# Weight stream of a decoder layer on eight cores: two tiles to a transfer of 1 MB, in HBM in order of use

## The chip, the cores and the metric

The kernel runs on all 8 NeuronCores of one Trainium2 chip. Every core computes 64 of the 512 output rows and reads all weights itself; the cores do not talk to each other. The metric is the device time of the slowest core in microseconds. Before the change it was 308.46 us, the median of 3 runs (307.56 to 308.99).

## The reference, cut to what matters

One decoder layer and a final norm, all in float32, with 512 tokens, D_MODEL 1024 and D_FF 2816. `c` is a vector of 1024 that modulates both halves of the layer.

```
mod = silu(c) @ w_mod + b_mod                    # 1024 x 6144
shift_m, scale_m, gate_m, shift_f, scale_f, gate_f = split(mod, 6)
h = modulate(rms_norm(x, g_mix), shift_m, scale_m)
q, k, v, u, vs, gate_a, gate_s = split(h @ w_in) # 1024 x 4608
y_attn = moba_attention(q, k, v) @ w_attn_br
y_sgu = spatial_gating(gelu(u), gelu(vs), ...) @ w_sgu_br
x = x + gate_m * ((sigmoid(gate_a)*y_attn + sigmoid(gate_s)*y_sgu) @ w_out)
h = modulate(rms_norm(x, g_ffn), shift_f, scale_f)
act, lin = split(causal_dwconv(h @ w_up), 2)     # 1024 x 5632
x = x + gate_f * ((silu(act) * lin) @ w_down)    # 2816 x 1024
return rms_norm(x, g_final)
```

## The kernel before, in words

All large weights pass through one ring in SBUF, `ring`, with 32 slots of 128 x 1024 float32 (512 KB each). A slot holds either a *mod* block, 128 outputs of w_mod with their 1024 inputs along the free axis, or a *tile*, eight blocks of 128 x 128 of another weight matrix. There are 48 mod blocks and 118 tiles, 166 places in all, some 87 MB. They lie in two HBM tensors, `w_modT` and `tiles`.

The list `STREAM` writes the order of the places out by hand: for each of the 8 chunks of x two mod blocks (scale and shift) and one k/v tile; then 20 more mod blocks; then 12 pairs of a tile and a mod block (four q tiles, four vs tiles, four u tiles, places 44 to 67); then the remaining 98 tiles (16 gate tiles, 8 of the branches, 8 of w_out, 44 of w_up, 22 of w_down). `PLACE` gives the place of each.

SP issues every copy (`load`, the `dma_start` at line 222). From place 32 on it first waits until the former content of the slot is used: `mod_used`, counted by DVE, or `tile_done`, counted by PE. Each slot has a semaphore `landed`; a consumer waits for its own place in `wait_landed`. Ahead of the ring SP issues c, x in four copies of 512 KB (`load_x`, line 214) and the per-channel columns; before the first q tile it issues the arrays of the spatial gate and the mask (lines 232 and 233), which have short rows.

The consumers, each in a fixed order of its own:

- DVE sums a mod block with `c_act` in one instruction of 1.2 us (line 367, in `sum_mods`). It takes two blocks per chunk of x during the k/v stage, then 24 in a row, then copies v out of PSUM (line 411), then takes eight more.
- PE runs the k/v stage over all 512 tokens (lines 600 and 604), the q tiles, then the vs tiles (lines 618 and 619), which need the banks that the copies of v free. After that nearly everything is `dense` (line 562), with 66 or 64 rows of tokens moving: u, gates (with attention between them), branches, w_out, w_up in 11 groups of four tiles, and w_down in 8 column chunks of 22 blocks.
- ACT and DVE follow each w_up group with the convolution, and each w_down chunk with the residual; ACT and POOL finish with the norm, and SP stores the result at the end.

The change touches `SLOTS`, `wait_landed`, `tile_at`, `load_x`, `load`, the loop that calls it, and `sum_mods`, and on the host the layout of the inputs.

Of the kernel before, what the change touches and what calls it, by code (L numbers as in the profile page):

```python
# [5 lines left out]
P = 128  # L6
CORES = 8
D_MODEL, SEQ, HEADS, HEAD_DIM = 1024, 512, 8, 64
# [4 lines left out]
KC = D_MODEL // P  # L13
# [14 lines left out]
TILE = 2 * N  # L28
BLOCKS = TILE // P
T_KV = 0  # L30
T_Q = T_KV + KC
# [6 lines left out]
UP_GROUPS = FC // 2  # L38
T_DOWN = T_UP + 2 * FC
TILES = T_DOWN + KC * FC // BLOCKS  # L40
SLOTS = 32


SHIFT_M, SCALE_M, GATE_M, SHIFT_F, SCALE_F, GATE_F = (KC * n for n in range(6))
MODS = [at + k for k in range(KC) for at in (SCALE_M, SHIFT_M)]
MODS += [at + k for at in (GATE_M, SCALE_F, SHIFT_F, GATE_F) for k in range(KC)]


EARLY_MODS, MIXED_TILES = 20, 12
STREAM = []  # L50
# [3 lines left out]
for n in range(MIXED_TILES):  # L54
    STREAM += [("tile", T_Q + n), ("mod", 2 * KC + EARLY_MODS + n)]
STREAM += [("tile", t) for t in range(T_Q + MIXED_TILES, TILES)]
assert len(STREAM) == TILES + len(MODS) and len(MODS) == 6 * KC
PLACE = {what: n for n, what in enumerate(STREAM)}

UP_BANKS = (0, 1, 6, 7)  # L60
# [15 lines left out]
ACT = mybir.ActivationFunctionType  # L76


def decoder_slice(nc, xT, cols_in, c_in, w_modT, tiles, w_near, w_far, keep_near, keep_far, b_tok, mask_in, out):
    with ExitStack() as ctx:  # L80
        def sem(name):
            return ctx.enter_context(nc.semaphore(name))

        def sb(name, shape):
            return ctx.enter_context(nc.sbuf_tensor(name, shape, F32))

        ring = sb("ring", [P, SLOTS, TILE])
        h = sb("h", [P, KC, SEQ])
        kT = sb("kT", [P, WC, SEQ])
        v = sb("v", [P, TT, WIDTH])  # L90
# [9 lines left out]
        mod = sb("mod", [P, 6 * KC])  # L100
# [38 lines left out]
        x_landed = [sem(f"x_landed{n}") for n in range(4)]  # L139
        sgu_landed = sem("sgu_landed")  # L140
        mask_landed = sem("mask_landed")
        landed = [sem(f"landed{n}") for n in range(SLOTS)]
        out_landed = sem("out_landed")
# [3 lines left out]
        tile_done = sem("tile_done")  # L147
        mod_used = sem("mod_used")
# [46 lines left out]
        out_ready = sem("out_ready")  # L195

        def wait_landed(engine, what):
            place = PLACE[what]
            engine.wait_ge(landed[place % SLOTS], 16 * (place // SLOTS + 1))

        def wait_tiles(engine, t):

            engine.wait_ge(tile_done, t)

        def tile_at(t):
            return ring[:, PLACE["tile", t] % SLOTS]

        block = ctx.enter_context(nc.Block())

        @block.sync  # L210
        def _(sp):
            def load_x(n):
                chunks = slice(n * KC // 4, (n + 1) * KC // 4)
                sp.dma_start(h[:, chunks], xT.rearrange("(c p) t -> p c t", p=P)[:, chunks]).then_inc(x_landed[n], 16)  # L214

            def load(place):
                kind, n = STREAM[place]
                if place >= SLOTS:
                    of, m = STREAM[place - SLOTS]
                    sp.wait_ge(mod_used if of == "mod" else tile_done, m + 1)  # L220
                source = w_modT[MODS[n]] if kind == "mod" else tiles[n]
                sp.dma_start(ring[:, place % SLOTS], source).then_inc(landed[place % SLOTS], 16)  # L222

            sp.dma_start(c_act[:1], c_in).then_inc(c_landed, 16)
            for n in range(4):
                load_x(n)
            sp.dma_start(cols[:], cols_in).then_inc(cols_landed, 16)  # L227
            for place in range(len(STREAM)):
                if place == PLACE["tile", T_Q]:
                    for to, of in ((spatial[:, 0], w_near), (spatial[:LATER, 1], w_far), (keep[:, 0], keep_near),  # L230
                                   (keep[:LATER, 1], keep_far), (bias[:], b_tok)):
                        sp.dma_start(to, of).then_inc(sgu_landed, 16)
                    sp.dma_start(mask[:], mask_in).then_inc(mask_landed, 16)
                load(place)
            for n in range(2):
                part = slice(n * WC, (n + 1) * WC)
                sp.wait_ge(out_ready, n + 1)
                sp.dma_start(out[:, part], final[:, part]).then_inc(out_landed, 16)
            sp.wait_ge(out_landed, 32)
# [112 lines left out]
        def _(dve):  # L352
            order = [0]
# [9 lines left out]
            def sum_mods(count):  # L363
                for i in range(summed[0], summed[0] + count):
                    wait_landed(dve, ("mod", i))
                    w = ring[:, PLACE["mod", i] % SLOTS]
                    dve.tensor_tensor_reduce(w, w, c_act[:], 1.0, 0.0, ALU.mult, ALU.add, mod_sum[:, MODS[i]:MODS[i] + 1]) \  # L367
                        .then_inc(mod_used, 1)
                summed[0] += count
# [10 lines left out]
            def early_mod(k):  # L380
                sum_mods(2)
                add_bias(SHIFT_M + k, 1)
                then(add_bias(SCALE_M + k, 1))
                find_gain(0, SCALE_M, C_GMIX, k, 1).then_inc(mod_ready, 1)
# [16 lines left out]
            for k in range(KC):  # L401
                dve.tensor_tensor(h[:, k], h[:, k], rstd[:], ALU.mult).then_inc(normed, 1)  # L402
                if k + 1 < KC:
                    early_mod(k + 1)
            sum_mods(24)
            for n in range(TT):
                if n < TT - 1:
                    dve.wait_ge(kv_done, WC + n + 1)
                else:
                    wait_tiles(dve, T_Q)  # L410
                dve.tensor_copy(v[:, n], bank[4 + n][:]).then_inc(v_ready, 1)  # L411
            sum_mods(4)

            dve.wait_ge(sgu_landed, 16 * 5)
# [142 lines left out]
        def _(pe):  # L557
# [7 lines left out]
            def dense(to, t, first, blocks, moving):  # L565

                for b in range(blocks):
                    at = slice((first + b) * P, (first + b + 1) * P)
                    ins = halves(to, tile_at(t)[:, at], moving(b), b == 0, b == blocks - 1)
                return ins  # L570
# [23 lines left out]
            for k in range(KC):  # L594
                t = T_KV + k
                pe.wait_ge(h_ready, k + 1)
                wait_landed(pe, ("tile", t))
                w = tile_at(t)
                for c in range(WC):
                    ins = pe.matmul(bank[c][:], w[:, c * P:(c + 1) * P], h[:, k], start=k == 0, stop=k == KC - 1)  # L600
                    if k == KC - 1:
                        ins.then_inc(kv_done, 1)
                for n in range(TT):
                    ins = pe.matmul(bank[4 + n][:], h[:, k, n * P:(n + 1) * P], w[:, N:], start=k == 0, stop=k == KC - 1)  # L604
                    if k == KC - 1 and n < TT - 1:
                        ins.then_inc(kv_done, 1)
                ins.then_inc(tile_done, 1)

            pe.wait_ge(k_ready, 3)
            for c in range(WC):  # L610
                wait_landed(pe, ("tile", T_Q + c))
                dense(turned(2)[:, c], T_Q + c, 0, BLOCKS, own_h).then_inc(tile_done, 1)
            pe.wait_ge(v_ready, 2)
            for j in range(KC // 2):
                wait_landed(pe, ("tile", T_VS + j))
                for half in range(2):
                    k, w = 2 * j + half, tile_at(T_VS + j)[:, half * N:(half + 1) * N]
                    pe.matmul(bank[4][:], h[:, k, :P], w, start=k == 0, stop=k == KC - 1)  # L618
                    ins = pe.matmul(bank[5][:LATER], h[:, k, P:WINDOW], w, start=k == 0, stop=k == KC - 1)  # L619
                ins.then_inc(tile_done, 1)  # L620
# [198 lines left out]
```

## Time and profile before

| | |
|---|---|
| median of 3 runs | 308.46 us (307.56 to 308.99) |
| the profiled execution | 309.68 us |
| its span on the slowest core (core 1) | 308.0 us |
| spans of all cores | 302.9 to 308.0 us |
| PE matmul busy, PE weight loads busy | 227.5 us (74%), 164.2 us (53%) |
| DVE, ACT, POOL busy | 127.6, 59.9, 5.3 us |
| DMA | 26129 packets, 90.78 MB, mean 295 GB/s |

The span runs from the first to the last instruction of a core; the time of the execution holds a little more around it. A busy share is an average over stages that have different limits. The page cuts the span into 40 equal slices: a digit is a busy share in tenths, PEclk is the granted clock of TensorE in tenths, and the last row gives the bytes that the core's 16 DMA engines moved. In lists of waits and in timelines, the name behind an arrow is what ended the idle time; "issue" means that the profile shows nothing the engine waited for.

### The profile page before, as it was taken

Reading aid. Unit: us, or ns where it says so; the run is one execution under the profiler, and the core shown is the slowest. Engines: PE = TensorE matmul, PEld = TensorE weight load, DVE = VectorE, ACT = ScalarE, POOL = GpSimd, SP = SyncE. Lnnn points to the kernel's source line nnn. Section 1 sums busy time; section 2 is a strip of 40 time slices with the busy share of each in tenths; the row PEclk is TensorE's granted clock in tenths of the full one; section 3 lists DMA queues with packets and bytes.
Section 4 is the critical chain, followed back from the end, with each engine's and each line's share of the span. In section 5 each row is a group of like instructions: output and inputs, shape, how many; then the busy total and the mean of one; then the engine's idle time right before and its main releaser. Section 6 shows DMA issues by size and latency. Waiting matters only on the chain.

```text
span 308.0 us, 8255 instructions; the slowest of 8 cores (302.9 to 308.0 us)
## 1 busy us (share of the span) xinstructions
PE 227.5 (74%) x3736; PEld 164.2 (53%) x3736; DVE 127.6 (41%) x330; ACT 59.9 (19%) x141; POOL 5.3 (2%) x16
## 2 busy tenths in 40 slices
PE   4229999999406699978887867585967556769794
PEld 1004444444105422666757867585966456669793
DVE  1799767587643736544403121422222332220012
ACT  2622121102000200153303201213213111140000
POOL 0100000000000000000000000000000000001110
PEclk9999999999955579999979798897869999978999
DMA  6999999999999999999999999999999999993001
GB/s 146 313 334 316 352 330 315 335 346 328 298 341 314 325 341 342 337 312 314 329 322 340 337 302 331 326 341 333 332 318 312 330 326 337 330 317 144 9 4 34
DMA packets 26129, 90.78 MB, mean 295 GB/s; under 512 B 3052, under 2 KB 3564, under 8 KB 26095
## 3 DMA queue, kind: packets, MB, share of 16 engines
q1 hardware_dynamic: 26095, 90.26, 89.5%
q8 instruction: 29, 0.48, 0.6%
q14 instruction: 5, 0.04, 0.0%
HBM read 89.99 MB, written 0.26 MB: 293 GB/s over the span
## 4 chain that ended last, share of the span: by engine, by line
PE 42%; DMA 27%; issue 13%; SPq 13%; DVE 4%; ACT 0%; DVEq 0%
PE bank L562 36%; DMA ring<-w_modT 21%; SPq L222 12%; DMA ring<-tiles 6%; DVE ring L367 2%; PE bank L712 1%; PE bank L627 1%; PE bank L580 1%; PE bank L642 1%; SPq L214 1%; PE bank L654 1%; PE bank L653 1%; DVE h L505 0%; SPq L227 0%; DVE h L501 0%
## 5 line engine op out<-in xcount | busy, mean ns | idle before, releaser
L562 PE MATMUL bank<-h,ring 128*64 128x66 f32 x2176 | 81.3, 240 | 44.4 <-issue 25.8
L562 PEld LDWEIGHTS bank<-h,ring 128*64 128x64 f32 x2176 | 77.2, 154 | 51.8 <-issue 46.4
L367 DVE CUSTOM_DVE_ANT_0 ring<-ring,c_act 128x1024 f32<-128x1024 f32 x48 | 58.5, 1224 | 39.5 <-DMA ring<-w_modT 39.5
L521 DVE SCALAR_TENSOR_TENSOR conv<-bank,cols,conv 128x64 f32<-128x64 f32 x88 | 18.9, 277 | 54.5 <-ACT conv L329 54.1
L600 PE MATMUL bank<-h,ring 128*128 128x512 f32 x64 | 30.4, 620 | 5.9 <-ACT h L273 5.9
L562 PE MATMUL bank<-glu,ring 128*64 128x64 f32 x704 | 25.2, 237 | 5.2 <-issue 5.2
L604 PE MATMUL bank<-ring,h 128*128 128x512 f32 x64 | 28.8, 592 | 0.0
L562 PEld LDWEIGHTS bank<-glu,ring 128*64 128x64 f32 x704 | 24.0, 152 | 5.9 <-issue 5.5
L329 ACT ACTIVATE conv<-bank,cols 128x64 f32<-128x64 f32 x44 | 14.2, 403 | 56.2 <-PE bank L562 56.2
L600 PEld LDWEIGHTS bank<-h,ring 128*128 128x128 f32 x64 | 12.7, 201 | 23.2 <-issue 23.2
L604 PEld LDWEIGHTS bank<-ring,h 128*128 128x128 f32 x64 | 12.2, 190 | 15.3 <-issue 15.3
L546 DVE SCALAR_TENSOR_TENSOR own<-bank,mod,own 128x64 f32<-128x64 f32 x8 | 2.3, 284 | 26.4 <-PE bank L562 26.4
L562 PE MATMUL bank<-merged,ring 128*64 128x66 f32 x256 | 10.0, 245 | 4.2 <-issue 3.7
L618 PE MATMUL bank<-ring,h 128*128 128x512 f32 x16 | 10.9, 769 | 2.3 <-DVE v L411 2.3
L273 ACT ACTIVATE h<-h,mod,gain 128x512 f32<-128x512 f32 x8 | 6.5, 813 | 30.1 <-DVE h L402 30.1
L562 PEld LDWEIGHTS bank<-merged,ring 128*64 128x64 f32 x256 | 9.5, 159 | 4.6 <-issue 3.9
L444 DVE CUSTOM_DVE_ANT_0 probs<-bank,mask 66x512 f32<-66x512 f32 x8 | 5.3, 683 | 15.2 <-PE bank L580 15.2
L619 PE MATMUL bank<-ring,h 128*64 128x512 f32 x16 | 9.6, 685 | 0.0
L254 POOL TENSOR_SCALAR final<-own,cols 128x64 f32<-128x64 f32 x8 | 3.5, 443 | 286.5 <-DVE own L546 286.5
L562 PE MATMUL bank<-u,ring 128*64 128x66 f32 x128 | 6.4, 262 | 1.9 <-issue 1.9
L618 PEld LDWEIGHTS bank<-ring,h 128*128 128x128 f32 x16 | 2.8, 218 | 9.0 <-issue 6.5
L294 ACT COPY probsT<-bank 128x264 f32<-128x264 f32 x8 | 2.7, 381 | 23.9 <-PE bank L580 23.9
(96 smaller groups left out, 154.3 us busy)
## 6 DMA issues: line engine op xcount, KB each, us to landing
ring<-tiles SPq DMA_DIRECT2D x118, 512.0 KB, 19.2
ring<-w_modT SPq DMA_DIRECT2D x48, 512.0 KB, 19.8
h<-xT SPq DMA_DIRECT2D x4, 512.0 KB, 7.9
spatial<-w_near SPq DMA_DIRECT2D x1, 264.0 KB, 14.4
out<-final SPq DMA_DIRECT2D x2, 128.0 KB, 1.8
spatial<-w_far SPq DMA_DIRECT2D x1, 132.0 KB, 11.5
bias<-b_tok SPq DMA_DIRECT2D x1, 132.0 KB, 15.5
mask<-causal_mask SPq DMA_DIRECT2D x1, 132.0 KB
```

The lines of the kernel that those rows point to most:

```text
L222: sp.dma_start(ring[:, place % SLOTS], source).then_inc(landed[place % SLOTS], 16)
L254: pool.tensor_scalar(final[:, c], own[:, c, HALO:], cols[:, C_GFINAL + c:C_GFINAL + c + 1], None, ALU.mult) \
L273: act.activation(h[:, k], h[:, k], ACT.Identity, scale=gain[:, 0, k:k + 1], bias=mod[:, SHIFT_M + k:SHIFT_M + k + 1]).then_inc(h_ready, 1)
L329: act.activation(conv[:, g % 3, j], turned(UP_BANKS[g % 4])[:, j, HALO:], ACT.Identity, scale=cols[:, C_WCONV + 2 * 2 * FC + at:C_WCONV + ...
L367: dve.tensor_tensor_reduce(w, w, c_act[:], 1.0, 0.0, ALU.mult, ALU.add, mod_sum[:, MODS[i]:MODS[i] + 1]) \
L444: dve.tensor_tensor_reduce(probs[:, e], bank[e][:ROWS], mask[:], -1.0, -MASKED, ALU.add, ALU.min, small[:ROWS, 8 + e:9 + e]).then_inc(scor ...
L521: ins = dve.scalar_tensor_tensor(out=conv[:, g % 3, j], in0=turned(UP_BANKS[g % 4])[:, j, tap:tap + OWN], scalar=cols[:, at:at + 1], in1=c ...
L562: ins = pe.matmul(to[at], w[:, at], moving, start=first, stop=last)
L600: ins = pe.matmul(bank[c][:], w[:, c * P:(c + 1) * P], h[:, k], start=k == 0, stop=k == KC - 1)
L604: ins = pe.matmul(bank[4 + n][:], h[:, k, n * P:(n + 1) * P], w[:, N:], start=k == 0, stop=k == KC - 1)
L618: pe.matmul(bank[4][:], h[:, k, :P], w, start=k == 0, stop=k == KC - 1)
L619: ins = pe.matmul(bank[5][:LATER], h[:, k, P:WINDOW], w, start=k == 0, stop=k == KC - 1)
```

## The change

Two consecutive places of `STREAM` form one ring entry. The ring has 16 entries of 128 x 2048 float32 (1 MB) in place of 32 slots of 512 KB; its size in SBUF is the same. On the host the mod blocks and tiles are put into one tensor, `stream`, in the order of `STREAM`, each pair interleaved by partition, so that a partition's 8 KB of an entry are contiguous in HBM; the copy of an entry has 128 rows of 8 KB. An entry has one semaphore: both of its places are waited for together, and it is reissued after both of its former contents are used. x is laid out by partitions as well, so that each of its four copies has rows of 4 KB in place of two of 2 KB.

```diff
-SLOTS = 32
+PAIR = 2
+SLOTS = 16
...
-        ring = sb("ring", [P, SLOTS, TILE])
+        ring = sb("ring", [P, SLOTS, PAIR * TILE])
...
         def wait_landed(engine, what):
+            entry = PLACE[what] // PAIR
+            engine.wait_ge(landed[entry % SLOTS], 16 * (entry // SLOTS + 1))
...
+        def lies_at(what):
             place = PLACE[what]
-            engine.wait_ge(landed[place % SLOTS], 16 * (place // SLOTS + 1))
...
+            return ring[:, place // PAIR % SLOTS, place % PAIR * TILE:(place % PAIR + 1) * TILE]
...
         def tile_at(t):
-            return ring[:, PLACE["tile", t] % SLOTS]
+            return lies_at(("tile", t))
...
-                sp.dma_start(h[:, chunks], xT.rearrange("(c p) t -> p c t", p=P)[:, chunks]).then_inc(x_landed[n], 16)
-
-            def load(place):
-                kind, n = STREAM[place]
-                if place >= SLOTS:
-                    of, m = STREAM[place - SLOTS]
-                    sp.wait_ge(mod_used if of == "mod" else tile_done, m + 1)
-                source = w_modT[MODS[n]] if kind == "mod" else tiles[n]
-                sp.dma_start(ring[:, place % SLOTS], source).then_inc(landed[place % SLOTS], 16)
+                sp.dma_start(h[:, chunks], xT[:, chunks]).then_inc(x_landed[n], 16)
+
+            def load(entry):
+                if entry >= SLOTS:
+                    for of, m in STREAM[(entry - SLOTS) * PAIR:(entry - SLOTS + 1) * PAIR]:
+                        sp.wait_ge(mod_used if of == "mod" else tile_done, m + 1)
+                sp.dma_start(ring[:, entry % SLOTS], stream[entry]).then_inc(landed[entry % SLOTS], 16)
...
-            for place in range(len(STREAM)):
-                if place == PLACE["tile", T_Q]:
+            for entry in range(len(STREAM) // PAIR):
+                if entry == PLACE["tile", T_Q] // PAIR:
...
-                load(place)
+                load(entry)
...
-                    w = ring[:, PLACE["mod", i] % SLOTS]
+                    w = lies_at(("mod", i))
...
-        "w_modT": a("w_mod")[0].T.reshape(6 * KC, P, D_MODEL),
-        "tiles": tiles,
+        "stream": np.stack([w_modT[MODS[n]] if kind == "mod" else tiles[n] for kind, n in STREAM])
+                    .reshape(-1, PAIR, P, TILE).transpose(0, 2, 1, 3).reshape(-1, P, PAIR * TILE),
...
-            "xT": x[order].T,
+            "xT": x[order].T.reshape(KC, P, SEQ).transpose(1, 0, 2),
```

## Rows read from the trace of the kernel before

**Rows 1.** Spans and granted clocks of the cores.

```profile
core 0: 302.9 us, clock 0.908
core 1: 308.0 us, clock 0.898
```

**Rows 2.** The page's 40 slices: PE, DMA share in tenths, GB/s.

```profile
PE   4229999999406699978887867585967556769794
...
DMA  6999999999999999999999999999999999993001
GB/s 146 313 334 316 352 330 315 335 346 328 298 341 314 325 341 342 337 312 314 329 322 340 337 302 331 326 341 333 332 318 312 330 326 337 330 317 144 9 4 34
```

**Rows 3.** Windows of core 1, busy time and count by engine.

```profile
core 1: us, PE busy (x) PEld busy (x) DVE busy (x) ACT busy (x) POOL busy (x), PEclk, DMA share, GB/s
20.00:67.00 47.00, 43.28 (x97) 19.18 (x98) 34.95 (x71) 6.50 (x8) 0.00 (x0) 1.00 1.00 331
...
92.00:131.00 39.00, 33.09 (x320) 16.65 (x322) 19.74 (x35) 3.30 (x6) 0.00 (x0) 0.74 1.00 332
131.00:200.00 69.00, 53.58 (x1192) 47.06 (x1188) 21.07 (x70) 17.94 (x47) 0.00 (x0) 0.91 1.00 323
...
240.00:270.00 30.00, 19.19 (x623) 18.63 (x624) 8.07 (x39) 5.96 (x20) 0.00 (x0) 1.00 1.00 330
...
285.00:308.00 23.00, 16.80 (x468) 15.74 (x465) 3.01 (x9) 1.86 (x7) 2.65 (x6) 0.97 0.05 16
```

**Rows 4.** Timelines of DVE and PE around the v copy: start, duration, what, idle before.

```profile
93.77 1.23 DVE L367 CUSTOM_DVE_ANT_0 ring<-ring,c_act 128x1024 f32<-128x1024 f32 x1 [5.19 <-DMA ring<-w_modT]
...
97.33 1.23 DVE L367 CUSTOM_DVE_ANT_0 ring<-ring,c_act 128x1024 f32<-128x1024 f32 x1 [2.33 <-DMA ring<-w_modT]
...
100.34 1.22 DVE L367 CUSTOM_DVE_ANT_0 ring<-ring,c_act 128x1024 f32<-128x1024 f32 x1 [1.78 <-DMA ring<-w_modT]
...
103.53 1.22 DVE L367 CUSTOM_DVE_ANT_0 ring<-ring,c_act 128x1024 f32<-128x1024 f32 x1 [1.96 <-DMA ring<-w_modT]
...
104.69 2.48 DVE L411 COPY v<-bank 128x512 f32<-128x512 f32 x4
...
106.02 2.07 PE L618 MATMUL bank<-ring,h 128*128 128x512 f32 x2 [2.32 <-DVE v L411]
```

**Rows 5.** Timeline of PE, w_up groups and the last stretch.

```profile
246.96 3.96 PE L562 MATMUL bank<-h,ring 128*64 128x66 f32 x127 [2.78 <-issue]
253.72 3.96 PE L562 MATMUL bank<-h,ring 128*64 128x66 f32 x128 [2.79 <-issue]
260.47 3.96 PE L562 MATMUL bank<-h,ring 128*64 128x66 f32 x127 [2.79 <-issue]
...
287.68 2.79 PE L562 MATMUL bank<-glu,ring 128*64 128x64 f32 x88
290.39 0.43 PE L712 MATMUL bank<-own_squares,ones 128*128 128x64 f32 x2
290.76 2.79 PE L562 MATMUL bank<-glu,ring 128*64 128x64 f32 x88
```

**Rows 6.** PE's waits between 131 and 285 us: total, times, longest.

```profile
PE bank L562 <- issue: 35.6, 17, 3.3
```

**Rows 7.** DMA view: page (first two), 200 to 270 us, 80 to 84 us; and the page's engines.

```profile
PE 227.5 (74%) x3736; PEld 164.2 (53%) x3736; DVE 127.6 (41%) x330; ACT 59.9 (19%) x141; POOL 5.3 (2%) x16
...
q8 instruction: 29, 0.48, 0.6%
...
q1 hardware_dynamic: 6262, 22.80, 98.9%
q8 instruction: 10, 0.16, 0.9%
...
DMA packets 668, 1.12 MB, mean 280 GB/s; under 512 B 240, under 2 KB 343, under 8 KB 668
q1 hardware_dynamic: 668, 1.12, 91.3%
```

**Rows 8.** The ring's copies: durations of SP's issues in ns, and median time to landing.

```profile
L222 SPq DMA_DIRECT2D ring<-tiles x118: 430/1332/4220, 5.9 to 268.6; - x118
L222 SPq DMA_DIRECT2D ring<-w_modT x48: 437/1090/5887, 4.5 to 109.9; - x48
...
ring<-tiles SPq DMA_DIRECT2D x118, 512.0 KB, 19.2
```

More of the change, by code:

```diff
@@ L56 @@
 STREAM += [("tile", t) for t in range(T_Q + MIXED_TILES, TILES)]
-assert len(STREAM) == TILES + len(MODS) and len(MODS) == 6 * KC
+assert len(STREAM) == TILES + len(MODS) and len(MODS) == 6 * KC and len(STREAM) % PAIR == 0
 PLACE = {what: n for n, what in enumerate(STREAM)}
@@ L76, with decoder_slice @@
 ACT = mybir.ActivationFunctionType
-def decoder_slice(nc, xT, cols_in, c_in, w_modT, tiles, w_near, w_far, keep_near, keep_far, b_tok, mask_in, out):
+def decoder_slice(nc, xT, cols_in, c_in, stream, w_near, w_far, keep_near, keep_far, b_tok, mask_in, out):
     with ExitStack() as ctx:
@@ L197, in wait_landed @@
         def wait_landed(engine, what):
-            place = PLACE[what]
-            engine.wait_ge(landed[place % SLOTS], 16 * (place // SLOTS + 1))
+            entry = PLACE[what] // PAIR
+            engine.wait_ge(landed[entry % SLOTS], 16 * (entry // SLOTS + 1))
         def wait_tiles(engine, t):
             engine.wait_ge(tile_done, t)
+        def lies_at(what):
+            place = PLACE[what]
+            return ring[:, place // PAIR % SLOTS, place % PAIR * TILE:(place % PAIR + 1) * TILE]
         def tile_at(t):
-            return ring[:, PLACE["tile", t] % SLOTS]
+            return lies_at(("tile", t))
         block = ctx.enter_context(nc.Block())
@@ L783 @@
         by_outputs(a("w_out")[0]), by_outputs(up), by_outputs(a("w_down")[0])])
+    w_modT = a("w_mod")[0].T.reshape(6 * KC, P, D_MODEL)
     shared = {
         "c": a("c"),
-        "w_modT": a("w_mod")[0].T.reshape(6 * KC, P, D_MODEL),
-        "tiles": tiles,
+        "stream": np.stack([w_modT[MODS[n]] if kind == "mod" else tiles[n] for kind, n in STREAM])
+                    .reshape(-1, PAIR, P, TILE).transpose(0, 2, 1, 3).reshape(-1, P, PAIR * TILE),
     }
@@ L807 @@
         })
-    names = ["xT", "columns", "c", "w_modT", "tiles", "w_near", "w_far", "keep_near", "keep_far", "b_tok", "causal_mask"]
+    names = ["xT", "columns", "c", "stream", "w_near", "w_far", "keep_near", "keep_far", "b_tok", "causal_mask"]
     shared = {name: np.ascontiguousarray(value) for name, value in shared.items()}
```

## The prediction, made before the changed kernel ran

> **What bounds the kernel now.** I read the page's slices first, then the table of windows, then the timelines of DVE and PE, then the DMA view in two stretches. The base is core 1, the slowest of eight, 308.0 us; its neighbour core 0 has 302.9 us [rows 1]. The profiled execution took 309.68 us, so 1.7 us lie outside the span; it is 1.2 us above the median of 308.46. About 0.5% (1.5 us) is what a measurement of this kernel tells from no change.
>
> In the slices the DMA engines are busy from the second slice to the 36th, at about 330 GB/s, and PE is not [rows 2]. The windows say it more sharply: DMA share 1.00 from 20 to 270 us at 323 to 332 GB/s, 0.05 after 285 us [rows 3]. So one copy stream of 90 MB runs back to back, and a last stretch of 23 us runs without it. Two things must be kept apart: where the stream's landings set the pace, and where something else does.
>
> Up to about 105 us the landings do. DVE sums each row block of w_mod (1.2 us) and idles until the next lands; at the end the last four start every 3.0 to 3.6 us, two ring places apart, then DVE copies v, and PE, waiting for v, goes on at 106.0 us [rows 4]. A place is 512 KB, 1.6 us at 328 GB/s, so both say the same.
>
> From 131 us on it is not the landings. PE works in groups of 128 matmuls and as many weight loads, 3.96 us each, then idles 2.8 to 2.9 us "for issue", so a group starts every 6.75 us; once the copies have stopped, three runs of 88, 2 and 88 matmuls follow with no gap at all [rows 5]. The gaps come to 35.6 us in 17 waits between 131 and 285 us [rows 6]. What recurs every 128 pairs? The DMA view has a second queue, "instruction": 29 packets, 0.48 MB in all; PE has 3736 + 3736 instructions, 258 to a packet, just one such group. It has 10 packets in the 70 us from 200 to 270, one per 7 us [rows 7]. So I read these gaps as PE waiting for its next block of instructions, which shares the 16 DMA engines with the weights. Without weight traffic a block arrives within the 4.0 us of a group (no gap); with it after about 6.75 us. At least 2.75 us of each fetch is therefore time behind weight rows. At 328 GB/s a 4 KB row takes an engine 0.20 us, so that is 14 rows or 56 KB queued ahead of it.
>
> PE falls behind through this: 6.75 us per four tiles, where the stream lands four in 6.4. When the stream ends at about 285 us, PE has 18 us of matmuls left, and 5 us of final norm and store follow.
>
> The Trainium skill, "Runtime: NRT & Kernel Launch", section "Instruction fetch mechanics", says that instructions are refilled in blocks of 16 KiB (256 instructions), and that crossing a block costs little and is mostly hidden. The block size agrees with 258 instructions to a packet; the hiding does not, the gaps are there. By that rule alone the gaps would have to be landings, and a 3% faster stream would pay over all its 280 us, 8.4 us; I go by the gaps' vanishing when the copies stop and by the 18 us that PE is behind then, and count the stream's gain on the first 100 us only.
>
> **The change, part by part.**
> *Rows of 8 KB in place of 4 KB.* 166 transfers of 128 rows become 83 of 128. What a row costs beyond its bytes can be estimated from two stretches [rows 7]: from 80 to 84 us, with the small spatial and bias rows, 668 packets of 1677 bytes on average take 4 us x 16 x 0.913 / 668 = 87 ns each; from 200 to 270 us, 6262 packets of 3641 bytes take 70 x 16 x 0.989 / 6262 = 177 ns. The line through both has 0.0457 ns per byte and 10.5 ns per packet. 8 KB now are two rows and a quarter of a completion packet (398 ns); afterwards one and an eighth (386 ns): 3.0% less. The lower bound is no gain, as the window rates hardly differ; the upper one 7%, the best slice (352 GB/s) against 328 [rows 2]. I take 3%. On the path it works on the 100 us up to the v copy: -3.0 us.
> *The time of a fetch behind the rows.* If it is a fixed number of bytes, it shrinks with the rate: 2.75 x 3% = 0.08 us, on 22 groups between 131 and 285 us: -1.8 us. If it is a fixed number of rows it doubles; that is the first rival. From below it is bounded by nothing lost, from above by the ring (below).
> *Two places to one semaphore.* The first of a pair lands up to 1.6 us later. The w_mod block that gates v is place 51, second of its pair: no delay. The q tiles are firsts, but PE reaches them ahead of v. In the last stretch PE is many tiles behind. I count +0.5 us, bounds 0 and 1.6.
> *16 entries of 1 MB.* A transfer lands 19.2 us after its issue [rows 8], so about 12 are queued. If the queue takes 12 transfers whatever their size, 12 of 16 entries are in flight, and only 8 tiles may lie landed and unused. SP then waits for PE sooner, but with up to 38 us of copies behind it: zero. That cover is gone only when PE lags by nearly the whole ring.
> *Half the issues on SP.* SP's 166 issues have a median of 1.1 to 1.3 us but a minimum of 0.43 [rows 8]; the long ones are it being held by a full queue, so fewer of them save nothing. The two waits before a reissue are queued ahead of nothing but later copies. The sgu copies stay at the same point of the stream.
> *x by partitions.* 2 MB in rows of 4 KB in place of 2 KB: 512 packets less, x 10.5 ns / 16 = 0.3 us, part of the 100 us above.
> Arithmetic, PE order and DVE order are untouched.
> Sum: -3.0 - 1.8 + 0.5 = -4.3 us. 309.7 becomes 305.4, and on the median 308.46 becomes 304.2; I say 304.5.
>
> **The rivals.**
> *A fetch waits for a number of rows (slower).* Place: PE's gaps from 131 us on. The 14 rows ahead of it are then 8 KB rows, 112 KB; the gap grows by 2.75 to some 5.5 us and a group takes 9.5. For all 22 groups that would be 60 us, but the ring stops it: PE cannot be further behind the stream than 32 tiles, eight groups of 4.0 us = 32 us, where it is 18 us behind today. Then SP waits, the queue thins out and fetches quicken. So +14 us, -3 of the first stretch: 309.7 + 11 = 320.7, or 319.5 on the median, 315 to 325 with its bounds. It decides from the point where a group passes 6.9 us, as then every group adds to the lag. For it: the gaps are nearly equal (2.78, 2.79, 2.79), as behind a queue of fixed depth. Against it: nothing in the rows tells 14 rows from 56 KB, since all rows there are 4 KB. That is the weak place of my forecast.
> *A fetch waits for one transfer's share.* Between these two: one transfer's eight rows on an engine are 1.6 us, which becomes 3.2; on average 0.8 us more per fetch, +9 us clipped by the ring, about 314. The rows speak against it, as 2.75 us is more than 1.6. The Trainium skill, "DMA: Bandwidth & Descriptors", section "Queues, rings and completion order", states it: each engine takes turns between its queues by packets, and drains a whole one (some 9 to 17 descriptors) before it switches. By that rule this change lengthens every fetch.
> *The rate does not move.* Either the copies still go in 4 KB pieces, or the memory that all cores read at once sets the rate; the windows show 323 to 332 GB/s whatever is loaded [rows 3]. Then 308.5 plus up to 1 us for the pairs: 308.8.
> *The gaps are landings.* Then PE follows the stream to its end, and 3% give 8.4 us: 300. Against it: PE would be done a group after the last landing, and it has four and a half groups left [rows 3, 5].
> *The stream gains its upper bound, 7%.* -7 - 4 + 0.5: 298. It is the far end of my own case.
>
> **How the numbers follow.** My case (fixed bytes, 1 to 5% of rate): 0.46, with 301 to 307.5 as its own range. Fixed rows: 0.27. One transfer's share: 0.07. No change of rate: 0.14. The gaps are landings: 0.02. Others, such as a wait in the smaller ring: 0.04, slower. The signs are near balance, so the range must reach the rivals: 299.5 to 321 holds my case, the unchanged one, the middle one and over half of the fixed-rows case, some 0.84. Faster by over 0.5% (under 306.9): 0.42 of my case, 0.01 of the unchanged rate and 0.02 if the gaps are landings: 0.45. Within 0.5%: 0.04 and 0.13: 0.17. Slower: 0.27 + 0.07 + 0.04: 0.38.
>
> **What would show it.** Rows right: about 13,000 packets in place of 26,095, and 335 GB/s or more from 20 to 270 us. First stretch right: the v copies start by 101.7 us instead of 104.7. Fetch right: groups of 128 still start every 6.6 to 6.8 us between 200 and 270 us, and PE has 17 to 18 us left when the copies stop. I am wrong if groups start every 8 us or more, if the windows near the end show a DMA share under 0.95, or if the w_mod sums come no sooner.

## The result and the profile after

The changed kernel took 306.2 us (median of 8 runs, 303.86 to 308.91) against 308.83 us for the kernel before (8 runs, 307.56 to 310.72); the ratio is 0.9884, with a 95% interval of 0.9847 to 0.9921. On two further chips it was 0.9888 (0.9835 to 0.9941) and 0.9848 (0.9818 to 0.9878). So it is faster by 1.1 to 1.5%, where 1.3% (304.5 of the 308.46 known then) had been forecast. In some runs the cores of one die have a lower granted clock than those of the other and take longer; every ratio here leaves such runs out.

The page of the kernel after, its slices on core 6, its DMA queues and its ring copies, beside [rows 2, 7, 8]:

```profile
DMA  6999999999999999999999999999999999980001
GB/s 177 351 332 351 339 351 344 339 341 342 285 362 342 334 348 354 331 338 339 339 320 348 320 334 338 339 331 348 331 341 338 327 335 335 324 296 21 4 4 35
DMA packets 13665, 90.77 MB, mean 300 GB/s; under 512 B 1724, under 2 KB 2236, under 8 KB 3007
...
q1 hardware_dynamic: 13631, 90.26, 88.3%
q8 instruction: 29, 0.48, 0.7%
...
ring<-stream SPq DMA_DIRECT2D x83, 1024.0 KB, 31.8
```

The same bytes go in 13,665 packets in place of 26,129. 23 of the first 36 slices are above their old value (on another core, so single slices say little), and the slice after the 36th has 21 GB/s where it had 144. The instruction queue is unchanged. Windows of the kernel after on core 1, the core of [rows 3], with the granted clock, the DMA share and the rate as the last three columns:

```profile
20.00:67.00 47.00, 42.39 (x93) 18.71 (x94) 37.58 (x77) 6.51 (x8) 0.00 (x0) 1.00 1.00 343
...
131.00:200.00 69.00, 55.22 (x1252) 49.60 (x1248) 17.92 (x62) 15.10 (x44) 0.00 (x0) 0.90 1.00 336
...
240.00:270.00 30.00, 22.02 (x603) 21.36 (x604) 9.87 (x46) 8.08 (x26) 0.00 (x0) 0.89 1.00 336
270.00:285.00 15.00, 11.80 (x304) 11.15 (x302) 1.13 (x4) 1.64 (x6) 1.77 (x4) 0.89 0.27 91
```

The DMA engines are as busy as before, and carry 343, 336 and 336 GB/s where [rows 3] have 331, 323 and 330: 1.8 to 4.0% more on this core. The medians over the eight cores are 329 and 338 GB/s from 20 to 95 us, and 327 and 335 from 130 to 265: 2.7 and 2.4% more. Now the two places where the forecast had looked for the effect. Timeline of DVE at the v copies, after, core 1, beside [rows 4]:

```profile
98.05 1.22 DVE L371 CUSTOM_DVE_ANT_0 ring<-ring,c_act 128x1024 f32<-128x1024 f32 x1 [2.19 <-DMA ring<-stream]
...
99.20 2.48 DVE L415 COPY v<-bank 128x512 f32<-128x512 f32 x4
```

On this core the v copies start at 99.2 us, 5.5 us sooner; but core 1 was the latest before. The medians over the eight cores of both profiles are 101.2 and 97.5 us, 3.7 us apart. These are two single profiles; over all the kernels profiled below, those with rows of 4 KB in this stretch have 99.1 to 101.2 us and those with rows of 8 KB 97.3 to 98.2, on average 2.2 us apart (leaving out quad and the three with another order). Timeline of PE, after, core 1, beside [rows 5]:

```profile
241.32 3.96 PE L566 MATMUL bank<-h,ring 128*64 128x66 f32 x127 [1.74 <-issue]
247.52 5.56 PE L566 MATMUL bank<-h,ring 128*64 128x66 f32 x128 [2.24 <-issue]
253.72 3.96 PE L566 MATMUL bank<-h,ring 128*64 128x66 f32 x127 [0.64 <-issue]
260.19 5.56 PE L566 MATMUL bank<-h,ring 128*64 128x66 f32 x128 [2.51 <-issue]
...
287.10 2.79 PE L566 MATMUL bank<-glu,ring 128*64 128x64 f32 x88
289.82 0.43 PE L716 MATMUL bank<-own_squares,ones 128*128 128x64 f32 x2
290.18 2.79 PE L566 MATMUL bank<-glu,ring 128*64 128x64 f32 x88
```

The groups take 3.96 or 5.56 us, as the granted clock goes up and down, and these four still start 6.2 to 6.5 us apart: a slow group only shortens the gap behind it. That is how a pace set from outside the engine looks. PE's waits on this core from 131 to 285 us, beside [rows 6]:

```profile
PE bank L566 <- issue: 34.0, 18, 3.9
```

No wait for a landing is in that list. Once the copies have stopped, the gaps are gone again. The copies now stop 8 us sooner than before (276.5 us against 284.5, medians), and PE's last weight matmul follows them by 19.3 us where it was 15.3: half of the gain in rate ends as a longer tail of PE, the other half as time.

### The profile page after: what moved, and what is told of

It is laid out like the page before. It is cut to its first block, busy times and chain, and to the rows that moved or that the text cites. A ratio compares the mean times of both kernels' runs of the same rounds, so it can differ in the third digit from the quotient of the medians.

```text
span 302.4 us, 8239 instructions; the slowest of 8 cores (298.5 to 302.4 us)
## 1 busy us (share of the span) xinstructions
PE 228.4 (76%) x3736; PEld 165.5 (55%) x3736; DVE 126.3 (42%) x330; ACT 59.9 (20%) x141; POOL 5.4 (2%) x16
## 2 busy tenths in 40 slices
DMA packets 13665, 90.77 MB, mean 300 GB/s; under 512 B 1724, under 2 KB 2236, under 8 KB 3007
## 4 chain that ended last, share of the span: by engine, by line
PE 44%; DMA 37%; issue 13%; DVE 3%; SPq 2%; ACT 0%; DVEq 0%
PE bank L566 37%; DMA ring<-stream 37%; PE bank L716 2%; DVE ring L371 1%; SPq L226 1%; PE bank L658 1%; PE bank L646 1%; PE bank L631 1%; PE bank L657 1%; PE bank L584 1%; SPq L220 1%; DVE h L509 0%; DVE h L505 0%; SPq L231 0%; DVE own_rstd L501 0%
## 5 line engine op out<-in xcount | busy, mean ns | idle before, releaser
L566 PE MATMUL bank<-h,ring 128*64 128x66 f32 x2176 | 84.1, 244 | 41.2 <-issue 26.9
L566 PEld LDWEIGHTS bank<-h,ring 128*64 128x64 f32 x2176 | 79.8, 158 | 48.1 <-issue 43.0
L371 DVE CUSTOM_DVE_ANT_0 ring<-ring,c_act 128x1024 f32<-128x1024 f32 x48 | 57.6, 1222 | 33.6 <-DMA ring<-stream 33.5
L333 ACT ACTIVATE conv<-bank,cols 128x64 f32<-128x64 f32 x44 | 14.2, 403 | 59.9 <-PE bank L566 59.9
L566 PE MATMUL bank<-glu,ring 128*64 128x64 f32 x704 | 23.6, 231 | 2.4 <-issue 2.4
L566 PEld LDWEIGHTS bank<-glu,ring 128*64 128x64 f32 x704 | 22.6, 146 | 2.9 <-issue 2.5
L608 PEld LDWEIGHTS bank<-ring,h 128*128 128x128 f32 x64 | 12.2, 190 | 15.3 <-issue 15.3
L566 PE MATMUL bank<-merged,ring 128*64 128x66 f32 x256 | 8.4, 223 | 5.4 <-issue 4.8
L448 DVE CUSTOM_DVE_ANT_0 probs<-bank,mask 66x512 f32<-66x512 f32 x8 | 5.3, 683 | 14.2 <-PE bank L584 14.2
L566 PEld LDWEIGHTS bank<-merged,ring 128*64 128x64 f32 x256 | 7.9, 137 | 5.8 <-issue 5.1
L566 PEld LDWEIGHTS bank<-u,ring 128*64 128x64 f32 x128 | 5.9, 172 | 2.3 <-issue 2.2
## 6 DMA issues: line engine op xcount, KB each, us to landing
ring<-stream SPq DMA_DIRECT2D x83, 1024.0 KB, 31.8
spatial<-w_far SPq DMA_DIRECT2D x1, 132.0 KB, 26.8
```

The source lines that it names most:

```text
L333: act.activation(conv[:, g % 3, j], turned(UP_BANKS[g % 4])[:, j, HALO:], ACT.Identity, scale=cols[:, C_WCONV + 2 * 2 * FC + at:C_WCONV + ...
L448: dve.tensor_tensor_reduce(probs[:, e], bank[e][:ROWS], mask[:], -1.0, -MASKED, ALU.add, ALU.min, small[:ROWS, 8 + e:9 + e]).then_inc(scor ...
L566: ins = pe.matmul(to[at], w[:, at], moving, start=first, stop=last)
```

## The experiments

Ratios are to the kernel before, timed on the same chip in the same job, with 95% intervals. Three chips were used: one for rows4k, late4k, early4k and order_only, one for after_again, quad, later_mods and no_up_copies, one for after_third, late4k_again, later_mods_again and later_512. later_mods and no_up_copies have no ratio.

| run | ratio | interval | v copies, median start us |
|---|---|---|---|
| rows4k | 0.9973 | 0.9943 to 1.0003 | 99.8 |
| late4k | 0.9946 | 0.9906 to 0.9986 | 98.2 |
| early4k | 0.9975 | 0.9947 to 1.0004 | 99.1 |
| order_only | 0.9992 | 0.9961 to 1.0024 | 99.6 |
| after_again | 0.9888 | 0.9835 to 0.9941 | 97.8 |
| quad | 1.0161 | 1.0102 to 1.0219 | 99.8 |
| after_third | 0.9848 | 0.9818 to 0.9878 | 97.8 |
| late4k_again | 0.9898 | 0.9859 to 0.9937 | 97.3 |
| later_mods_again | 0.9861 | 0.9824 to 0.9897 | 89.4 |
| later_512 | 0.9907 | 0.9876 to 0.9938 | 88.5 |

**rows4k**, the same 83 transfers, each in 256 rows of 4 KB:

```diff
-                sp.dma_start(ring[:, entry % SLOTS], stream[entry]).then_inc(landed[entry % SLOTS], 16)
+                sp.dma_start(ring[:, entry % SLOTS].rearrange("p (r n) -> p r n", r=2), stream[entry].rearrange("r p n -> p r n")) \
+                    .then_inc(landed[entry % SLOTS], 16)
...
-                    .reshape(-1, PAIR, P, TILE).transpose(0, 2, 1, 3).reshape(-1, P, PAIR * TILE),
+                    .reshape(-1, PAIR, P, TILE),
```

> The changed kernel with its 83 transfers of 1 MB, 16 entries and pairs, but with each transfer in 256 rows of 4 KB in place of 128 rows of 8 KB. Theory (what a row costs beyond its bytes makes the gain): about 24,700 packets again, 328 to 332 GB/s from 20 to 270 us, v copies as in the kernel before, ratio to before 0.998 to 1.003. Rival (the gain comes with the size of a transfer, whatever its rows): 338 to 343 GB/s and a ratio of 0.985 to 0.991, as the change has.

The rates, medians over the cores, were 333.5 GB/s from 20 to 95 us and 329 from 130 to 265, where the changed kernel has 338 and 335, and most of the gain was gone: 0.9973, just outside the range of the theory and far from that of the rival. It is the length of the row that counts; transfers of 1 MB in short rows gain at most 0.6%. (The changed kernel itself was not timed on this chip.)

**order_only**, one place to an entry:

```diff
-PAIR = 2
-SLOTS = 16
+PAIR = 1
+SLOTS = 32
```

> The changed kernel with one place to an entry and 32 entries: one tensor in order of use and x by partitions, but transfers of 512 KB in rows of 4 KB. Theory (neither the order in HBM nor x is worth anything that can be measured, x at most 0.3 us): ratio 0.998 to 1.002. Rival (order in HBM makes the copies faster): over 333 GB/s in the windows and a ratio under 0.995.

330.5 and 329 GB/s, ratio 0.9992: neither the order in HBM nor the layout of x is worth anything measurable in the time of the slowest core, as forecast. The middle core is not quite unmoved: its span, averaged over the runs that the ratio uses, is 305.5 us against 306.5 for the kernel before.

**late4k and early4k**, long rows in one part of the stream only (the host lays the two parts out accordingly):

```diff
-                sp.dma_start(ring[:, entry % SLOTS], stream[entry]).then_inc(landed[entry % SLOTS], 16)
+                to, source = ring[:, entry % SLOTS], stream[entry]
+                if entry >= 26:
+                    to, source = to.rearrange("p (r n) -> p r n", r=PAIR), stream[entry].rearrange("p n -> (p n)").rearrange("(r p n) -> p r n", r=PAIR, p=P)
+                sp.dma_start(to, source).then_inc(landed[entry % SLOTS], 16)
```

> The changed kernel with rows of 8 KB in entries 0 to 25 (places 0 to 51, up to the w_mod block that the v copies wait for) and rows of 4 KB from entry 26 on. Theory (only the first 100 us turn the stream's rate into time, later PE is paced by its instruction blocks): v copies as early as in the changed kernel, ratio to before 0.986 to 0.992. Rival (the rate of the later stream counts as well, by shorter waits of the instruction blocks or by landings): less than half of the gain, 0.994 to 1.000.

> The other way round: rows of 4 KB in entries 0 to 25, of 8 KB from entry 26 on. Theory: v copies as late as in the kernel before, ratio 0.997 to 1.002, although the stream ends 3 to 5 us sooner. Rival (the later stream counts): 0.988 to 0.995.

late4k gave 0.9946, inside the range of its rival, with an interval that reaches to 0.9906; early4k gave 0.9975, inside that of the theory, though its stream ended as early (276.2 us, median) as that of the changed kernel. The slowest core alone hides something here: the span of the middle core, averaged as above, is 304.1 us in late4k and 304.2 in early4k, against 305.5 in order_only. By it long rows in the later part are worth as much as in the early one. As this chip had not run the changed kernel itself, late4k was run again on a further chip, beside the changed kernel:

> The changed kernel, as the measure for the three below on their chip. Ratio to before 0.984 to 0.993 on two chips so far, so the same here.

> Rows of 8 KB in entries 0 to 25 and of 4 KB from entry 26 on, again, now beside the changed kernel itself. Its first measurement (0.9946) lies between the two theories. Only the first stretch counts: level with the changed kernel to within 0.002. The later stretch counts too: 0.004 to 0.007 above it.

0.9898 beside 0.9848: the changed kernel is ahead by 0.005, about a third of its gain, though the intervals overlap. That is what the second expectation names, and the first (level to within 0.002) is missed. So long rows in the first 26 entries bring about two thirds, and those behind them are not worth nothing. It is not the pace of the w_up groups: their starts are 6.82 us apart on average in late4k_again and 6.85 in after_third (66 and 61 distances under 9 us, all cores).

What differs is where the copies stop, and with them the gaps. For the w_down stage, the last of PE's, the traces give (medians over the eight cores):

| run | copies stop, us | first and last w_down matmul, us | copies still run in the stage for | the stage takes |
|---|---|---|---|---|
| early4k | 276.2 | 274.5, 298.8 | 1.6 | 24.7 |
| after_third | 274.9 | 272.6, 297.3 | 1.7 | 24.7 |
| later_mods_again | 275.3 | 271.4, 296.2 | 4.7 | 25.1 |
| order_only | 281.4 | 274.3, 301.5 | 7.5 | 27.7 |
| late4k_again | 279.1 | 271.1, 298.2 | 8.7 | 26.8 |
| after | 276.5 | 267.9, 295.8 | 9.0 | 27.6 |
| later_512 | 281.2 | 270.6, 299.3 | 10.0 | 28.5 |
| before | 284.5 | 269.7, 299.5 | 14.2 | 29.8 |

Over the 104 cores of all profiles but that of no_up_copies, a microsecond by which the copies reach further into this stage makes it 0.34 us longer (correlation 0.85). An estimate from the pace says about as much: where a group takes 4.0 us without copies and 6.8 with them, each microsecond with copies does the work of 0.59, so 0.41 is lost. late4k_again begins the stage 1.5 us before after_third and ends it 0.9 us behind. So a later stream that ends sooner pays by ending PE's gaps sooner. This is read from the traces; no run isolates it.

**no_up_copies**, the direct test of what the gaps are. It leaves out the copies of w_up and w_down and the waits for them, so its feed-forward half is computed from other weights:

```diff
             entry = PLACE[what] // PAIR
+            if entry >= COPIED:
+                return
...
-            for entry in range(len(STREAM) // PAIR):
+            for entry in range(COPIED):
```

> The changed kernel without the copies of w_up and w_down (entries 50 to 82) and without the waits for them: PE multiplies by what the ring holds from earlier entries, so the feed-forward half is not the reference's. Theory (the gaps of 2.8 us are instruction blocks queued behind weight rows): with no copies the w_up groups start every 4.0 to 4.2 us, with gaps under 0.3 us. Rival (the gaps come from PE's own sequencer or from the banks and the convolution): they stay at 2 us or more.

Timeline of PE on core 4, the whole w_up stage:

```profile
189.51 44.02 PE L570 MATMUL bank<-h,ring 128*64 128x66 f32 x1408 [3.11 <-DVE h L517]
```

And the DMA view of the same core from 200 to 240 us:

```profile
DMA packets 12, 0.19 MB, mean 5 GB/s; under 512 B 0, under 2 KB 0, under 8 KB 0
q8 instruction: 11, 0.18, 1.7%
```

1408 matmuls, 11 groups, run in 44.02 us without a single gap, 4.00 us a group, while the instruction queue goes on with 11 packets in 40 us and has the engines nearly to itself. With the weights' copies a group started every 6.8 to 6.9 us. The bank waits, the convolution and PE's order are the same in both; the waits for landings are gone as well, but the list above has none in this stretch. The whole kernel took 275.9 us (3 runs, 274.65 to 276.79), some 31 us less than the changed one.

The trace of the changed kernel has the link itself. On core 1 instruction packets of 16 KB end at 239.86, 246.19, 252.30 and 258.88 us, and the groups start at 241.32, 247.52, 253.72 and 260.19: each 1.3 to 1.5 us behind. On all cores, from 131 to 285 us, the 135 waits "for issue" of over 0.6 us end 0.9 to 1.6 us after an instruction packet does, and the 140 of the kernel before 0.7 to 1.6 us. Such a packet takes 0.96 us (median) in both kernels and 1.01 in no_up_copies, so what the copies lengthen is the time before it starts. The cause of the gaps is shown: instruction blocks that are late because of the weight copies.

**quad**, rows of 16 KB and transfers of 2 MB:

```diff
-PAIR = 2
-SLOTS = 16
+PAIR = 4
+SLOTS = 8
```

> Four places to an entry, 8 entries, transfers of 2 MB in 128 rows of 16 KB. By the line of the prediction (0.0457 ns per byte, 10.5 ns per packet) a further 1.6% of rate: 341 to 346 GB/s from 20 to 67 us. Theory (an instruction block waits for a number of bytes): groups of 128 matmuls still start every 6.7 to 7.1 us; the coarser landings cost up to 3 us around the vs tiles, so a ratio of 0.984 to 0.996. Rival (it waits for a number of rows, of which the change still showed too little): groups every 8 us or more, ratio over 1.00.

1.0161: slower, and outside the theory's range. The ratio rests on two of its seven runs, but all seven took 311.8 us or more, where eight of the eleven runs of the kernel before took less. The groups start 7.13 us apart on average (70 distances), 0.2 to 0.3 more than in the other kernels, so the rival's 8 us are not there, and its ratio over 1.00 has another cause. The rate rose by less than the line said: 340 GB/s from 130 to 265 us against 336.5 in after_again, 1.0% in place of 1.6. From 20 to 95 us it is 338 to 339 GB/s on cores 4 to 7, but only 327 to 336 on cores 0 to 3, and there the stream itself stops for a while. Core 0 of quad, from 80 to 105 us, and SP's waits between 80 and 110 us:

```profile
80.00:105.00 25.00, 21.59 (x161) 11.36 (x159) 13.10 (x24) 4.01 (x6) 0.00 (x0) 0.81 0.81 276
...
SPq L225 <- PE bank L609: 24.2, 2, 16.4
```

The same window on core 0 of after_third, where the granted clock from 24 to 80 us is about the same (0.84 against 0.86):

```profile
80.00:105.00 25.00, 21.84 (x158) 10.68 (x157) 12.88 (x23) 4.02 (x6) 0.00 (x0) 0.77 0.99 328
```

An entry is reissued only when all four places in it are used, and there are only eight. Here SP waits up to 16.4 us for a k/v tile, and the DMA share falls to 0.81 (0.81 to 0.90 on cores 0 to 3); with 16 entries of two it stays at 0.99. On cores 4 to 7 of quad, where the granted clock was 1.00 from 24 to 80 us and PE used the k/v tiles sooner, the share stays at 0.99 to 1.01. The first tile of an entry is also usable only when the fourth has landed: PE's wait at the vs tiles is 4.1 to 6.6 us on cores 0 to 3 of quad and at most 3.3 on the cores of after_third. The v copies are 2 us later (99.8 against 97.8), and the w_up stage begins 4.2 us later (199.9 against 195.7 in after_again, medians). The step from 1 to 2 gained more rate than it cost in granularity; the step from 2 to 4 does not. How its loss divides between the stopped stream, the coarser landings and the slower groups is not shown.

**after_again**, for the chip of that job:

> The changed kernel once more, on the chip of the three below. Every theory: ratio to before 0.985 to 0.992, as measured for the change; if it is nearer to 0.995, the gain differs from chip to chip.

It gave 0.9888.

**later_mods**, an attempt to turn the freed rate into time. Where the granted clock is 1.00, PE has nothing to do between the k/v stage and the q tiles while 20 w_mod blocks land (6.6 us on core 1 of after); moved later, they let PE start its paced stretch sooner:

```diff
-EARLY_MODS, MIXED_TILES = 20, 12
+EARLY_MODS, MIXED_TILES = 8, 12
...
-STREAM += [("tile", t) for t in range(T_Q + MIXED_TILES, TILES)]
+LATE_MODS = 2 * KC + EARLY_MODS + MIXED_TILES
+for t in range(T_Q + MIXED_TILES, TILES):
+    STREAM += [("tile", t)]
+    if t in [T_GATES + 4 * g + 3 for g in range(4)] + [T_UP + 4 * g + 3 for g in range(KC)]:
+        STREAM += [("mod", LATE_MODS)]
+        LATE_MODS += 1
...
-            sum_mods(24)
+            sum_mods(EARLY_MODS)
...
+                if g < KC:
+                    sum_mods(1)
+            then(add_bias(GATE_F, KC))
```

> The changed kernel with the w_mod blocks later in the stream: 8 in place of 20 after the k/v stage, one after each fourth gate tile and one after each of the first eight w_up groups. The stream's bytes are the same. Theory (from the q tiles on PE is paced by instruction blocks, not by landings, while the early w_mod blocks hold it up): q tiles start right after the k/v stage at 80 us in place of 92, the gates by 110 us in place of 125, groups still every 6.8 us where the stream lets them, PE nearly level with the stream at its end (about 275 us), total 288 to 294 us, ratio 0.93 to 0.96. Rival (PE follows the landings from 131 us on): the later stretch is as long as before and DVE waits for w_mod blocks among its own work, ratio 0.98 or more.

> The w_mod blocks later in the stream, again, since one die of its first profile was disturbed (die 1: 290 us against 302 of the changed kernel). Theory (from the q tiles on PE is paced by instruction blocks): ratio to before 0.950 to 0.960. Rival (die 1 of that chip only had a better clock): 0.975 or more.

In the first of these the two dies went different ways, so it has no ratio: in its profile the cores of die 1 had a median span of 290.1 us, beside 302.3 for die 0 and 301.9 for die 1 in after_again. The second run gave 0.9861, and the changed kernel 0.9848 beside it: nothing gained. The windows of the two show why. later_mods, core 4:

```profile
24.00:67.00 43.00, 43.00 (x95) 18.75 (x94) 31.15 (x70) 5.70 (x7) 0.00 (x0) 1.00 1.00 338
67.00:92.00 25.00, 25.00 (x176) 11.66 (x174) 12.67 (x21) 4.01 (x6) 0.00 (x0) 1.00 1.01 329
```

later_mods_again, core 1:

```profile
24.00:67.00 43.00, 43.00 (x81) 18.27 (x82) 31.73 (x70) 5.70 (x7) 0.00 (x0) 0.85 1.00 340
67.00:92.00 25.00, 25.00 (x49) 10.40 (x47) 2.08 (x3) 2.34 (x4) 0.00 (x0) 0.81 1.00 338
```

The clock granted to the k/v stage, where PE is busy without a pause in both, was 1.00 in one and 0.85 and then 0.81 in the other (and so on die 0 of the first); eight k/v matmuls took 3.60 and 4.38 us. The stage ended at 81 us in the one, and at 92 us in the other, about when the q tiles of the changed kernel land anyhow (PE begins them at 88.7 to 98.1 us on core 1 of after). Timeline of PE, later_mods_again, core 1:

```profile
83.74 4.38 PE L614 MATMUL bank<-h,ring 128*128 128x512 f32 x8
87.94 4.38 PE L618 MATMUL bank<-ring,h 128*128 128x512 f32 x8
92.25 4.60 PE L576 MATMUL bank<-h,ring 128*64 128x66 f32 x128
```

Where landings bound the first 100 us, as in the kernels before and after, a slower k/v stage costs nothing, since PE only waits less behind it. Once the landings are out of the way it costs its full 11 us. What the order is worth at the higher clock can be read from the timed runs of both kernels on one chip, core by core. In the six runs of later_mods twelve cores had a mean granted clock of 0.918 or more, and spans of 288.3 to 293.1 us (median 290.2); the other 36 had 299.1 to 307.1 (301.8). In the six of after_again six cores had 0.89 or more, and 298.3 to 302.5 us (300.1); the other 42 had 298.1 to 309.3 (302.6). So the order is worth some 10 us to a core with the higher clock and about 1 us to the others. The time of the kernel is that of its slowest core, so it gains only where all cores have that clock, and in no run of later_mods did they.

**later_512**, that order with the old transfers:

```diff
-PAIR = 2
-SLOTS = 16
+PAIR = 1
+SLOTS = 32
```

> The same order with the transfers of the kernel before: one place to an entry, 32 entries, 512 KB in rows of 4 KB. PE waits 0 us for landings from 80 us on in later_mods, and the v copies wait for the k/v stage there. Theory (the faster stream pays only where PE or DVE waits for landings): nothing left for the 1 MB transfers to gain but the k/v stage, ratio within 0.004 of later_mods_again. Rival (the rate counts everywhere, through the waits for instruction blocks): 0.008 or more above it.

0.9907 against 0.9861: 0.0046, nearer to the theory than to the rival and outside both ranges; the intervals overlap. With no wait of PE for the stream from 93 us on (the list of core 1 has none in either kernel) the 1 MB transfers still bring about 0.5%. It is the same remainder as in late4k_again, and it has the same place. Both kernels begin w_up at 195.3 and 195.6 us and w_down at 270.6 and 271.4; then later_512 takes 28.5 us for w_down and later_mods_again 25.1, as its copies stop 5.9 us sooner. The first 176 matmuls of w_down on core 1, later_512:

```profile
274.01 5.46 PE L576 MATMUL bank<-glu,ring 128*64 128x64 f32 x126 [3.18 <-issue]
281.19 1.67 PE L576 MATMUL bank<-glu,ring 128*64 128x64 f32 x50 [1.71 <-issue]
```

And later_mods_again:

```profile
274.22 2.32 PE L576 MATMUL bank<-glu,ring 128*64 128x64 f32 x72 [0.73 <-issue]
276.86 3.48 PE L576 MATMUL bank<-glu,ring 128*64 128x64 f32 x104 [0.32 <-DVE glu L541]
```

## Why the prediction was right, and where it was not

*The bound, first stretch: right.* Landings set the pace up to the v copies; rates 2.7% higher (medians) brought them 3.7 us forward in the first pair of profiles and 2.2 us on average of all kernels, where 3.0 was forecast. Core 1 alone would have shown 5.5. The forecast let this lead last to the end. In the first pair only 1.9 us of it are left where w_up begins (194.3 and 192.4 us) and where w_down begins (269.7 and 267.9).

*The price of a row: right in size, a little high.* The line of 10.5 ns per packet and 0.0457 ns per byte gives 343 ns for the mean packet of 7276 bytes between 200 and 270 us; core 1 has 3202 of them there:

```profile
q1 hardware_dynamic: 3202, 23.30, 99.0%
```

70 x 16 x 0.990 / 3202 = 346 ns. Without any gain these bytes would have taken 354 ns, at the rate of [rows 7], so the line's 3.0% came out as 2.2% there. At 16 KB (quad) 1.6% came out as 1.0. The median packet of a row in the records takes 159 ns with 4 KB, 309 with 8 KB and 611 with 16 KB: 2.8% less than twice the former, then 1.1%.

*The bound from 131 us on: right.* The gaps are late instruction blocks (no_up_copies). The lag of PE behind the stream was put at 18 us; its last weight matmul ends 15.3 us after the copies in the kernel before (median), and 19.3 after the change, where 17 to 18 was the sign. The Trainium skill, "Runtime: NRT & Kernel Launch", section "Instruction fetch mechanics", calls the crossing of a block mostly hidden; it is with an idle queue (no gap in 11 groups), and it is not under a full weight stream (2.8 us a group in [rows 5]).

*What a block waits for: the forecast's choice held against its rivals.* This was its weakest step, between a number of bytes and a number of rows. Groups start 6.80 us apart before and 6.92 after (means over 68 and 70 distances), with rows of twice the size, and 7.13 with four times. Under the rule of rows it would have been 9.5 and more. A wait of a fixed time, whatever is queued, would look the same as one for a number of bytes: the rates differ by 3% only, and nothing here tells the two apart. "DMA: Bandwidth & Descriptors", section "Queues, rings and completion order", of the Trainium skill, with whole packets of 9 to 17 descriptors drained before a switch, would have added up to 1.6 us after the change, by an estimate from the 0.20 us of a 4 KB row; 0.1 us was seen, and 0.3 in quad.

*The term for shorter waits: missed, and another one left out.* "-1.8 us" for 22 fetches behind a faster queue did not come: the distance of the groups grew by 0.1 us instead of shrinking by 0.08. The forecast counted the stream's rate on the first 100 us only and put its earlier end at nothing. But the gaps end with the copies, and these stopped 8 us sooner: w_down took 27.6 us in place of 29.8, and the last weight matmul came 3.6 us sooner, of which 1.8 were there when w_down began. That is also where the 0.5% of the later rows lies (late4k_again, later_512). The sum of -4.3 us was 0.7 too much against the 3.6 that the ratio gives (0.0116 of 308.8). That it came so near is partly luck: half of the lead at the v copies was lost on the way, the second term did not come, and the one that was left out made up for them.

*Pairs: +0.5 us, plausible, not isolated.* In the changed kernel PE reaches the vs tiles with a wait for a landing (0.7 us on core 1 of after, 2.8 on core 5 of after_again) where [rows 4] show one for v. rows4k, which has the pairs and not the rows, is not slower than the kernel before, so their cost is within its interval.

*The ring of 16 entries and SP's issues: right at zero.* Copies take 31.8 us to land in place of 19.2, so about ten are queued rather than twelve, and the DMA share is 0.99 or 1.00 up to 270 us. With 8 entries (quad) it is zero no longer.

## What to carry to other kernels

Before a faster copy stream is paid for, find the stretch in which landings end the waits: here it was the first third, and less than the whole of that lead reached the end. Behind it a faster stream paid only by ending sooner, as the gaps for instructions ended with it. Regular gaps "for issue" after every 128 matmuls and loads are instruction blocks; they vanish where the copies stop, and an experiment without the copies shows it in one look. Make rows longer before transfers larger, and stop when the first tile of a transfer has to wait for the last, or when the ring has so few entries that the stream waits for one. Compare waits only between cores with the same granted clock in the stage before: at 1.00 core 5 of after waits 13.6 us for landings from 20 to 200 us, at 0.84 core 5 of after_again 3.2.

## What the runs showed of the hardware that was not expected

- An instruction block of PE arrives within 4.0 us with idle DMA engines, and after 6.8 to 6.9 us under a full stream with rows of 4 or 8 KB, though its own packet takes about 1 us in either case.
- Rows of 8 KB in place of 4 KB raised the rate of eight cores reading at once from 329 to 338 GB/s per core (20 to 95 us) and from 327 to 335 (130 to 265 us); 16 KB gave 340 in the later stretch, and in the early one no more than 339 on any core.
- The clock granted to one and the same k/v stage was 1.00 on the first chip and 0.84 (median of the cores, 24 to 80 us) in the profiles of after_again and after_third, with total times equal within 1.5 us, because the stage had slack. Both values also occurred on one chip in one profile, a die each (quad and later_mods: 1.00 on cores 4 to 7, 0.84 to 0.86 on cores 0 to 3).
